# Asking for the w_up pieces of a mixture of experts from ScalarE's queue instead of SyncE's

### Which function is being tuned?

```python
for g in range(N_EXPERT_GROUPS):
    cg = combine * (g_top == g).astype(jnp.float32)[:, None]
    a = jnp.einsum('td,edf->tef', hf, w_gate[g])     # 1024 -> 256
    b = jnp.einsum('td,edf->tef', hf, w_up[g])       # 1024 -> 256
    act = (jax.nn.silu(a) * b) * cg[..., None]
    y = y + jnp.einsum('tef,efd->td', act, w_down[g]).astype(jnp.float32)   # 256 -> 1024
```

### What does the change do?

ScalarE asks for the w_up piece of expert e + 4 itself, right after the Silu of expert e, for which it has already waited until the gate and up matmuls of expert e are done. SyncE asks for the gate and down pieces alone, with the waits they had. The pieces of the first four experts are loaded as before. (Passes after the first, for an expert with more than 104 rows, are changed in the same way; they don't run with these inputs.)

```diff
+        def of_expert(src, e):
+            return src[e] if isinstance(e, int) else src[bass.ds(e, 1)].rearrange("a p k f -> (a p) k f")
...
-            def load(e, it, u, part=None):
+            def load(e, it, u, which, wait_used=True):
                 parts = ((gate_v, wgu[u][:, 0], s_gp, PAIRS), (up_v, wgu[u][:, 1], s_gp, PAIRS), (down_v, wdn[u][:], s_down, 1))
...
+                for n, (src, dst, s_used, each) in enumerate(parts):
+                    if n not in which:
+                        continue
+                    if wait_used:
                         wait(sp, s_used, (it - WB + 1) * each)
...
+                    sp.dma_start(dst, of_expert(src, e)).then_inc(s_wn[u] if src is down_v else s_wl[u], 16)
...
             with sp.Fori(1, GE // WB) as i:
                 for u in range(WB):
-                    load(i * WB + u, i * WB + u, u)
+                    load(i * WB + u, i * WB + u, u, (0, 2))
...
                 act.activation(sg[0:CAP, :], ps[0:CAP, 2 + b, 0:F], ACT.Silu).then_inc(s_sg, 1)
+                if not (isinstance(i, int) and i == GE // WB - 1):
+                    act.dma_start(wgu[u][:, 1], of_expert(up_v, i * WB + u + WB)).then_inc(s_wl[u], 16)
                 if not last(i, u):
```

More of the change, by code:

```diff
@@ L529, in build @@
         BIAS, LN_G, LN_B, SCALE = 0, GR, 2 * GR, 3 * GR
+        gate_v = I["w_gate"][0].rearrange("g e (p c) f -> (g e) p c f", p=P)
+        up_v = I["w_up"][0].rearrange("g e (p c) f -> (g e) p c f", p=P)
+        down_v = I["w_down"][0].rearrange("g e (p c) d -> (g e) p c d", p=P)
+        def of_expert(src, e):
+            return src[e] if isinstance(e, int) else src[bass.ds(e, 1)].rearrange("a p k f -> (a p) k f")
         PREP = 10
@@ L615, in store @@
                 sp.dma_start(dst, x1[0:n, t, :]).then_inc(s_out, 16)
-            gate_v = I["w_gate"][0].rearrange("g e (p c) f -> (g e) p c f", p=P)
-            up_v = I["w_up"][0].rearrange("g e (p c) f -> (g e) p c f", p=P)
-            down_v = I["w_down"][0].rearrange("g e (p c) d -> (g e) p c d", p=P)
-            def load(e, it, u, part=None):
+            def load(e, it, u, which, wait_used=True):
                 parts = ((gate_v, wgu[u][:, 0], s_gp, PAIRS), (up_v, wgu[u][:, 1], s_gp, PAIRS), (down_v, wdn[u][:], s_down, 1))
-                for src, dst, s_used, each in parts if part is None else parts[part:part + 1]:
-                    if part is None:
+                for n, (src, dst, s_used, each) in enumerate(parts):
+                    if n not in which:
+                        continue
+                    if wait_used:
                         wait(sp, s_used, (it - WB + 1) * each)
-                    s1 = src[e] if isinstance(e, int) else src[bass.ds(e, 1)].rearrange("a p k f -> (a p) k f")
-                    sp.dma_start(dst, s1).then_inc(s_wn[u] if src is down_v else s_wl[u], 16)
+                    sp.dma_start(dst, of_expert(src, e)).then_inc(s_wn[u] if src is down_v else s_wl[u], 16)
             EARLY_LOADS = {2: ((0, 0),), 3: ((0, 1),), 4: ((0, 2), (1, 0)), 5: ((1, 1),), 6: ((1, 2),),
@@ L642, in _ @@
                         sp.wait_ge(s_o, TILES + 3 * e)
-                        load(e, 0, e, part)
+                        load(e, 0, e, (part,), False)
             h2_store(TILES - 2)
-            load(2, 0, 2, 2)
+            load(2, 0, 2, (2,), False)
             h2_store(TILES - 1)
             sp.wait_ge(s_o, 2 * TILES)
-            for part in range(3):
-                load(WB - 1, 0, WB - 1, part)
+            load(WB - 1, 0, WB - 1, (0, 1, 2), False)
             sp.wait_ge(s_xg[0], 16)
@@ L657, in _ @@
                 with sp.Fori(1, n_pass) as p:
-                    with sp.Fori(0, GE // WB) as i:
+                    for u in range(WB):
+                        load(u, p * GE + u, u, (0, 1, 2))
+                    with sp.Fori(1, GE // WB) as i:
                         for u in range(WB):
-                            load(i * WB + u, p * GE + i * WB + u, u)
+                            load(i * WB + u, p * GE + i * WB + u, u, (0, 2))
             sp.wait_ge(s_tx, n_pass * GE)
```

### Where does the old version spend its time?

The page is one execution under the profiler, slowest core; times in us unless marked ns, Lnnn a source line. Parts: engine busy times, 40 slices in busy tenths (PEclk is TensorE's granted clock), DMA queues, the critical chain, the costliest instruction groups (busy, mean ns, idle before and its releaser), DMA issues.

```text
span 955.8 us, 13489 instructions
## 1 busy us (share of the span) xinstructions
PE 919.9 (96%) x5016; PEld 812.6 (85%) x5016; DVE 699.2 (73%) x951; ACT 440.1 (46%) x694; POOL 90.8 (9%) x109
## 2 busy tenths in 40 slices
PE   7999999999999998999999998999999999999984
PEld 6999999999999998999888887787878787687741
DVE  5648797778878877447621358899889897889947
ACT  6612221312121149723301334778787876678723
POOL 0000000010000000000000003231212122231200
PEclk9999999999999999999999999999999999999998
DMA  9020111111111211013511757499999999999458
GB/s 300 10 67 23 45 45 45 39 36 45 56 45 56 67 45 45 23 34 100 161 45 62 276 196 270 148 354 381 367 375 378 365 363 372 370 382 380 183 211 355
DMA packets 73801, 170.13 MB, mean 178 GB/s; under 512 B 10907, under 2 KB 48299, under 8 KB 60401
## 3 DMA queue, kind: packets, MB, share of 16 engines
q1 hardware_dynamic: 64529, 152.05, 44.6%
q0 software_dynamic: 9216, 17.32, 5.6%
HBM read 156.83 MB, written 22.47 MB: 188 GB/s over the span
## 4 chain that ended last, share of the span: by engine, by line
PE 85%; DVE 5%; DMA 5%; ACT 3%; issue 1%; SPq 0%; DVEq 0%; POOLq 0%; ACTq 0%
PE ps L1668 41%; PE ps L1949 15%; PE ps L1856 10%; PE ps L1927 9%; DMA wgu<-in_w_up 3%; PE ps L1942 3%; PE ps L1905 2%; PE ps L1810 2%; DMA yy<-YK 1%; PE ps L1797 1%; DVE x L1642 1%; DVE x L1628 1%; PE ps L1913 1%; PE ps L1691 1%; DMA xs<-in_x_prompt 1%
## 5 line engine op out<-in xcount | busy, mean ns | idle before, releaser
L1668 PE MATMUL ps<-hT,w_hi 128*128 128x352 f32 x1344 | 328.6, 326 | 0.8 <-DVE hT L1077 0.8
L1668 PEld LDWEIGHTS ps<-hT,w_hi 128*128 128x128 f32 x1344 | 235.1, 188 | 1.9 <-DVE hT L1077 1.2
L1668 PE MATMUL ps<-hT,w_lo 128*128 128x352 f32 x672 | 218.0, 324 | 0.0
L1151 DVE SCALAR_TENSOR_TENSOR C<-V,w_dw,C 128x1086 f32<-128x1086 f32 x120 | 154.9, 1347 | 0.3
L1517 DVE TENSOR_TENSOR wgu_lo<-wgu,wgu_hi 128x1024 fp32r<-128x1024 f32 (+1 forms) x128 | 133.8, 1087 | 11.5 <-ACT wgu_hi L982 11.3
L982 ACT ACTIVATE wgu_hi<-wgu 128x1024 fp32r<-128x1024 f32 x124 | 113.8, 955 | 27.9 <-DMA wgu<-in_w_up 22.2
L1668 PEld LDWEIGHTS ps<-hT,w_lo 128*128 128x128 f32 x672 | 125.9, 187 | 0.0
L1949 PE MATMUL ps<-wgu_hi,XT_hi 128*128 128x512 f32 x224 | 100.6, 449 | 0.0
L1856 PE MATMUL ps<-wo_hi,hT 128*128 128x512 f32 x288 | 91.6, 399 | 1.2 <-DVE wo_lo L1231 1.2
L1084 DVE TENSOR_TENSOR w_lo<-w_raw,w_hi 128x1024 fp32r<-128x1024 f32 (+1 forms) x44 | 45.3, 1029 | 63.9 <-ACT w_hi L784 63.9
L1544 DVE TENSOR_TENSOR wdn_lo<-wdn,wdn_hi 128x1024 fp32r<-128x1024 f32 x62 | 73.2, 1222 | 22.3 <-ACT wdn_hi L1018 22.3
(11 more groups left out here) (258 smaller groups left out, 1487.2 us busy)
## 6 DMA issues: line engine op xcount, KB each, us to landing
wgu<-in_w_gate SPq DMA_DIRECT2D x32, 1024.0 KB, 13.9
wgu<-in_w_up SPq DMA_DIRECT2D x32, 1024.0 KB, 17.3
wdn<-in_w_down SPq DMA_DIRECT2D x32, 1024.0 KB, 12.7
w_raw<-in_w_in SPq DMA_DIRECT2D x28, 512.0 KB, 3.8
yy<-YK SPq DMA_DIRECT2D x8, 1024.0 KB, 12.6
xs<-in_x_prompt SPq DMA_DIRECT2D x8, 512.0 KB, 7.6
wo_raw<-in_w_out SPq DMA_DIRECT2D x8, 512.0 KB, 4.8
xr<-in_x_prompt SPq DMA_DIRECT2D x16, 256.0 KB, 2.7
```

Source lines behind the costliest of these rows:

```text
L1151: op = dve.scalar_tensor_tensor(out=C[:, g, :], in0=V[:, g, k:k + CWID], scalar=w_dw[:, g, k:k + 1], in1=C[:, g, :], op0=ALU.mult, op1=ALU ...
L1668: op = pe.matmul(ps[:, bank_of(m, c), 0:CH], a[s][:, k, :], r[:, k, c * CH:(c + 1) * CH], start=(k == 0 and q == 0), stop=(k == K - 1 and ...
```

### How fast was the old version?

| | |
|---|---|
| median of 3 runs | 957.1 us |
| profiled execution: its own time | 957.66 us |
| span of its trace | 955.8 us |
| PE / PEld busy in the span | 96% / 85% |
| DVE / ACT / POOL busy | 73% / 46% / 9% |
| a gate piece, from issue to landing (median of 32) | 13.9 us |
| an up piece | 17.3 us |
| a down piece | 12.7 us |

### Faster or slower?

Slower: a run takes 0.98% more time than it did.

The changed kernel took 965.69 us (median of 4 runs, 963.68 to 970.25), the kernel before 956.72 in the runs beside it: a ratio of 1.0098, 95% interval 1.0056 to 1.0140. It is slower, by about 9 us, where about 3 us faster had been forecast. In five later runs it gave 1.0089 (1.0058 to 1.0120).

The account below looks back on a forecast made before the run. TensorE was taken to bound the expert stage at 9.49 us per expert, apart from one 6.3 us stall on late weights; about half of it, 3.1 us, off 957.1 gave 954.0 us, 8 times in 10 between 949.5 and 961.0.

Parts of the forecast that it names:

- one piece, 2.8 us, is done ahead of time: Early in the expert loop, 615 to 620 us: idle engines take one 1.05 MB w_up piece early, 2.8 us at 374 GB/s.
- the stall of 6.3 us around 800 to 844 us: Expert loop: weight transfers fall behind, five steps take 53.77 us instead of 47.43; all that the change can win.
- its 3.1 us: Expected gain in the expert loop: about half of the stall, taking 957.1 us to 954.0.
- The step that failed: Later in the expert loop, engines full: asking earlier moves no more bytes, and w_up shares the engines with the gate piece.
- give back at most one piece, 2.8 us: Later in the loop: w_up sharing engines with the gate piece needed first may cost up to 2.8 us.
- The rival it named: Expert loop: gate pieces land 5.6 us later, ScalarE stops, TensorE stalls repeatedly; about 961 us; 0.22 for slower by over 0.3%.
- ScalarE's issue: In each expert step ScalarE takes over an issue of about 0.4 us, counted as free because it has gaps.

### Why was the prediction wrong?

**The main cause.** With the up pieces in ScalarE's queue, a third one beside SyncE's and GpSimd's, the gathers of the experts' rows take nearly twice as long to land, 20.6 us (median) in place of 11.3. TensorE, which by an estimate from the trace needs them about 20.8 us after they are asked for, waits at the transposes of the rows: 13.6 us in the trace, where it had not waited for them at all. The kernel took 965.69 us against 956.72. With the same third queue, but each gather asked for 5.0 us earlier, the waits for gathers were gone and the time was 959.99 us (1.0044 of the kernel before) and, in a second run, 959.21 (1.0037): more than half of the loss came back. With the up pieces asked for early in the one queue of SyncE, the gathers took 11.2 us and the kernel 954.49 us, 0.23% faster than before (0.03 to 0.43%).

**What the prediction had right.** It said that the engines stand idle early in the loop just when the up piece could be asked for, and that one piece, 2.8 us, is done ahead of time. The window from 615 to 620 us went from 52 to 251 GB/s, and counted from the same matmuls in both traces the first three steps moved 0.9 MB more. What this piece is worth in time isn't shown apart from other things. With one queue and early asking the time lost in the loop fell from 6.5 to 3.7 us. But the stall of 6.3 us around 800 to 844 us, which the prediction put down to late weights and halved to get its 3.1 us, holds 1.8 us that TensorE's matmuls took longer at a granted clock down to 0.50 (834 to 836 us), behind a gap of 1.4 us; the trace with one queue has no such fall. That 2.8 us were forecast for a piece and 2.8 us fewer were lost is chance.

**The step that failed.** "Later the engines are full, so asking earlier moves no more bytes; it only changes the order", and the up piece "shares the engines with the gate piece". The list of those who share stopped at the weights. The gathers and scatters go through the same engines in a queue of GpSimd's. Nothing had waited for them, so the sum had no term for them: it let the new order give back at most one piece, 2.8 us, and the way to a slower time went through gate pieces alone. That nothing waited was a matter of some 9 us of spare time, which a second queue of weights used up; TensorE's waits for gathers, put at nothing, measured 13.6 us. The Trainium skill, page "DMA: Bandwidth & Descriptors", section "Queues, rings and completion order", says that each DMA engine takes turns between the queues that have work, packet by packet. The trace agrees: with a second weight queue GpSimd's gathers went from 11.3 to 20.6 us, while the up pieces, now alone in theirs, went from 17.3 to 11.4. The turns themselves no run here shows.

**The rival it named.** That gate pieces land late and stop ScalarE was given as the way to a slower time, about 961 us. Gate pieces did land late (20.7 us in place of 13.9), but in the changed kernel ScalarE waited only 6.6 us for them: a reading that fits is that TensorE, held up by the rows, gave them time. With the gathers asked for earlier this wait came forward, 36.2 us on ScalarE, and the kernel stood at 1.0044. So it is the second limit, behind the gathers, and may be a part of what is left there; what it costs alone was not isolated.

**The lower rate is no cause.** From 640 to 860 us the changed kernel moved 360 GB/s where 371 had been moved, which by itself would fit the loss. But with the third queue and earlier gathers it was 370, and with the third queue and late asking 371. A reading that fits, not tried: while TensorE waits, buffers come free later and less is asked for.

**ScalarE's issue.** That ScalarE now asks for the piece itself was counted as free, and early in the loop, where it was looked at, it was: 0.35 us beside the Silu, with the 0.35 us wait for the transposes' end behind it unchanged.

**What stays open.** Moving the gather ahead of the scatter costs 0.24% without the third queue; why it costs anything was not tried. The third queue costs 0.98% where gathers are late. Where they are early it costs 0.1 to 0.2% over that control (1.0044 and 1.0037 against 1.0024), and the intervals overlap, so that a cost beside the gathers' lateness isn't shown. With the third queue but the up piece asked for 4 us later, at about the old time, the kernel took 962.40 us (1.0059, 1.0034 to 1.0084); whether asking early adds to the cost of the queue is open. So is what a second weight queue of another engine would do.

### What carries over to other kernels?

Before a stream of loads is put in a queue of its own, list everything else that goes through the same DMA engines, and read for each how long it takes to land and how long it may take: what nothing waits for today may have only a few microseconds to spare. Where the engines are full, a new queue adds no bytes; it takes from the other queues, and it pays only if those have the time. To ask for a piece earlier, changing the order in the existing queue was enough here, and it kept a gain, if a small one (0.23%).

### What was not expected of the hardware?

In these runs a gather's time to land in full engines hung on how many queues were active, and not only on the bytes under way: at 371 GB/s from 640 to 860 us in the kernels with one and two weight queues alike, and with weight pieces that took 49.5 us in sum to land in both, the gathers took 11.6 us with one (the kernel before) and 19.7 with two and late asking. And the DMA share said nothing of the lower rate: it stood at 1.02 with 359 GB/s (740 to 760 us, the change) and with 374 (800 to 820 us, before), so a full share is no measure of the work that is done.

The Trainium skill, page "DMA: Bandwidth & Descriptors", section "Rules for kernel authors", states that spreading DMAs over several issuing engines doesn't help bandwidth, since they run on the same 16 DMA engines and interleave. The runs agree: 371 GB/s over 640 to 860 us with one weight queue, 370 and 371 with two where TensorE was held up little.
